# Differential attention inside a tuned two-block kernel: the two maps of a head merged before they are transposed

## The chip, the cores and the metric

The kernel runs on one core of one Trainium2 chip. The metric is the device time of one execution in microseconds; of the kernel before three executions were timed. Engine names: TensorE (PE in the rows, PEld its weight loads), VectorE (DVE), ScalarE (ACT), GpSimd (POOL), SyncE (SP), which issues the weight DMAs.

## The reference

Two model blocks are computed for one sequence of 256 tokens of width 1024, all in fp32. Each block has two layers, and each layer is a feed-forward part, a mixer and another feed-forward part, with a root-mean-square norm ahead of each. The mixers are: pooling with block attention (twice), a gated delta rule with retention, and dilated attention with differential attention. Only the last is touched here:

```python
cq, ck, cv, dq, dk, dv = split_cols(h @ w_in, IN1_SPLITS)          # six widths of 512
cq = apply_rope(cq.reshape(B, S, DIL_HEADS, DIL_DH), cos128, sin128) * DIL_DH ** -0.5
ck = apply_rope(...)
o_c = dilated_attention(cq, ck, cv)                                 # 4 heads of 128
q1, q2, k1, k2 = ...                                                # 4 heads, each with two q and two k of width 64
attn = softmax(q1 k1^T, causal) - lam * softmax(q2 k2^T, causal)
o_d = attn @ dv                                                     # 4 heads of 128
o_d = rmsnorm(o_d, diff_norm) * (1.0 - lambda_init)
return concatenate([o_c, o_d]) @ w_out
```

So a differential head has two softmax maps and one value product of their difference. `lam` is a scalar made of four learned vectors.

## The kernel before

The weights are far larger than the on-chip memory and are streamed: 1 MB pieces of 128 x 2048, through three slots. A product in fp32 is made of three fp32r matmuls: ScalarE writes the high part of a piece (`split_hi`, w_hi), VectorE subtracts it from the piece to get the low part (`split_lo`, w_lo), and TensorE multiplies high by high, low by high and high by low (`three`, L1655 to L1657). While TensorE works on piece p of a mixer, `ahead(n0 + p)` on ScalarE and on VectorE splits piece p + 2. ScalarE's split waits until TensorE has used up piece p - 1, VectorE's waits for ScalarE's. A piece of the input product is two groups (`tt` 0 and 1, the two tiles of 128 tokens) of 12 matmuls.

The order of the work is written out by hand, engine by engine. Each engine runs its own list of instructions in order, and semaphores tie the lists together. In `dil_diff` there are sixteen pieces: twelve for the input product (`chunk_piece`; two pieces each for dq, dk, dv, cq, ck, cv) and four for the output product (`product`). Small attention steps are put between the groups of matmuls of pieces 6 to 11 (`with_tile`, counted by `step`) and of the output product (`between`, counted by `slot`).

A differential map goes this way: scores on TensorE for the two maps of a pair (`scores_of_pair`, L1878, fp32 matmuls with 64 rows); scale and mask on VectorE, which also makes it an SBUF map, and the negated row maxima (`soft`, L1515, L1518, L1519); exp in place on ScalarE with the row sums (`exp_map`, L594); three transposes of 128 x 128 on TensorE (`turn_probs`, L1887; a map is 128 x 384, since the upper right quarter of the causal 256 x 256 is left out); a copy of these to SBUF on ScalarE (`take_probs`, L602); the value products on TensorE (`values`, L1898, L1900, L1901). All eight maps of the four heads go through all of it, one by one, with two buffers. When the two maps of a head are through, VectorE scales both products by the reciprocal row sums, the second also by minus lambda, and adds them (`take_pair`, L1386 to L1393, six operations). ScalarE squares the head (`square_head`), VectorE and GpSimd make the reciprocal root (`head_mean_square`, `head_rstd`), VectorE norms it (`norm_head`, L1420). The rotation of dq, dk and ck is four VectorE operations (`rope`, L1504 to L1507); that of cq is four GpSimd operations (`rotate_cq`, L371 to L380). `take` (L586) evicts a finished 512-wide chunk of the input product on ScalarE. At the first step of piece 11 TensorE transposes the first two normed heads (`turn_pair`, L1860), and then the rotated ck (`turn_heads`, L1852).

Of the kernel before, what the change touches and what calls it, by code (L numbers as in the profile page):

```python
# [72 lines left out]
def build(nc, program, t):  # L73
# [16 lines left out]
    with ExitStack() as ctx:  # L90
# [63 lines left out]
        cq_steps = sem("cq_rotation_steps")  # L154
# [38 lines left out]
        exp_done = sem("exp_done")  # L193
        pt_done = sem("probs_transposed")
# [86 lines left out]
        B = carve(dict(probs=768, probs_t=768, cq=1024, ck=1024, cv=1024, dq=1024, dk=1024, dv=1024, rot=1024, rot_q=1024,  # L281
# [27 lines left out]


# [35 lines left out]
        def _(pool):  # L346
# [22 lines left out]
            def rotate_cq(k):  # L369

                pool.wait_ge(act_evac, evac0[k] + 8)  # L371
                q, rot = heads(B["cq"], P), heads(B["rot_q"], P)
                tab = B["rope_wide"].rearrange("p (c t d) -> p c t d", c=2, t=TT)
                b = lambda v: v.unsqueeze(2).broadcast_to([P, TT, 4, v.shape[2]])
                nc.gpsimd.tensor_tensor(rot[:, :, :, 0:64], q[:, :, :, 64:P], b(tab[:, 1, :, 0:64]), ALU.mult)
                nc.gpsimd.tensor_tensor(rot[:, :, :, 64:P], q[:, :, :, 0:64], b(tab[:, 1, :, 64:P]), ALU.mult).then_inc(cq_steps, 1)
                pool.wait_ge(cq_steps, 1)
                nc.gpsimd.tensor_tensor(q, q, b(tab[:, 0]), ALU.mult).then_inc(cq_steps, 1)
                pool.wait_ge(cq_steps, 2)
                nc.gpsimd.tensor_tensor(q, q, rot, ALU.add).then_inc(cq_ready, 1)  # L380

# [40 lines left out]
            for k in range(norms):  # L422
# [15 lines left out]
                if program[k] == "dil_diff":  # L438
                    rotate_cq(k)
                    for h in range(4):  # L440
                        head_rstd(head_norm0[k] + h, 2, 2 * h)
# [5 lines left out]
        def _(act):  # L447
# [141 lines left out]
            def exp_map(g, i):  # L589

                act.wait_ge(max_ready, g + 1)
                pr = A["probs"][:, (g % 2) * 384:(g % 2) * 384 + 384]
# [23 lines left out]
            def pool_attn(k, i):  # L616
                n0, e0, g0 = first_piece[k], evac0[k], map0[k]
                u, q, kk, v = (tok(A[name]) for name in ("u", "q", "k", "v"))
                for p in range(PIECES["pool_attn"]):
# [24 lines left out]
                    for step in steps_of(p, 9, 0):  # L644
                        if 2 <= step < 10:
                            take_probs(g0 + step - 2)
                        if step < 8:
                            exp_map(g0 + step, step)
# [144 lines left out]
            def dil_diff(k):  # L793
                n0, g0, c0 = first_piece[k], map0[k], turned0[k]
                order = ("dq", "dk", "dv", "cq", "ck", "cv")
                d4, sq = heads(B["diff"], P), B["sq"].rearrange("p (n w) -> p n w", w=P)
                def square_head(h):
# [6 lines left out]
                for p in range(PIECES["dil_diff"]):  # L804
# [12 lines left out]
                    for step in steps_of(p, 6, 1):  # L817
                        if 2 <= step < 10:
                            take_probs(g0 + step - 2)
                        if step < 8:  # L820
                            exp_map(g0 + step, step)
# [11 lines left out]
                    if p == 11:  # L833
                        act.wait_ge(ot_done, o_turn0[k] + 2)
                        pair_high(7, second_half)
                        exp_map(g0 + 8, 0)
                        exp_map(g0 + 9, 1)
                    if p == 12:
                        take_probs(g0 + 9)
                        exp_map(g0 + 10, 2)  # L840
                        exp_map(g0 + 11, 3)
                    if p == 13:
                        take_probs(g0 + 11)
# [68 lines left out]
        def _(dve):  # L912
# [457 lines left out]
            def dil_diff(k):  # L1370
# [11 lines left out]
                def take_pair(h):  # L1382

                    dve.wait_ge(pv_done, g0 + 2 * h + 2)
                    i = 2 * h
                    link(nc.vector.reciprocal(expsum[:, 1, :, i:i + 2], expsum[:, 0, :, i:i + 2]))  # L1386
                    second = expsum[:, 1, :, i + 1]
                    link(nc.vector.tensor_scalar(second, second, lam[:, 5:6], None, ALU.mult))
                    for tt in range(TT):
                        prod = B["prod"][:, tt * P:(tt + 1) * P]  # L1390
                        link(nc.vector.tensor_scalar(prod, bank[7][:, tt * 256 + P:tt * 256 + 256],
                                                     expsum[:, 1, tt, i + 1:i + 2], None, ALU.mult))
                        ins = nc.vector.scalar_tensor_tensor(out=d4[:, tt, h], in0=bank[7][:, tt * 256:tt * 256 + P],  # L1393
                                                             scalar=expsum[:, 1, tt, i:i + 1], in1=prod, op0=ALU.mult, op1=ALU.add)
                    ins.then_inc(o_ready, 1)


# [26 lines left out]

                last = PIECES["dil_diff"] - 1
                for p in range(last + 1):
                    if p == 13:
                        take_round(g0 + 9, 0, 2, x4[:, :, 0])
                    if p == 14:
                        pair_low(bt0[k] + 3, 5, first_half)  # L1430
                    if 6 <= p < 10:
                        soft(g0 + 2 * p - 11, 0.125, B["mask"])
                    if p not in (11, last):
                        ahead(n0 + p)
                    if p == 1:
# [1156 lines left out]
```

## Time and profile before

| | us |
|---|---|
| median of 3 runs (2046.03 to 2046.18) | 2046.17 |
| the profiled execution | 2046.47 |
| its span in the profile | 2044.4 |
| TensorE busy | 2033.6 (99%) |
| VectorE busy | 1619.0 (79%) |
| ScalarE busy | 1003.1 (49%) |
| GpSimd busy | 67.8 (3%) |

The span is the time from the first to the last instruction that the profiler recorded; the execution's own time is 2.1 us longer. The chain that ended last is TensorE's for 97% of the span. The whole of `dil_diff` lies at about 1740 to 1860 us; differential maps are worked on from 1778 to 1818 us. A TensorE instruction's duration in the rows runs to its modelled end and overlaps the next one, so what a step costs TensorE is read from start to start. The durations of the other engines also overlap a little where nothing is waited for.

### The profile page before, as it was taken

The page shows a single profiled execution, that of the slowest core. Times are in us where ns is not written, and L with a number is a line of the kernel's source. Part 1 is how long each engine was busy: PE and PEld are TensorE (multiplying, and loading weights), DVE is VectorE, ACT ScalarE, POOL GpSimd, SP SyncE. Part 2 cuts the span into 40 slices and gives each one's busy share as a digit, 9 for nine tenths or more (in the row PEclk, how much of TensorE's full clock was granted, in tenths as well). Part 3 has the DMA queues.
Part 4 walks back from the last instruction along what each step waited for, and adds up shares of the span by engine and source line. Part 5 has one row for each costly group of instructions (what it writes and reads, how often), then busy time and mean ns, then how long its engine had stood idle before and what let it go on. Part 6 is the DMA issues. An engine that isn't in the chain of part 4 may idle for free.

```text
span 2044.4 us, 26897 instructions
## 1 busy us (share of the span) xinstructions
PE 2033.6 (99%) x9622; PEld 1691.1 (83%) x9622; DVE 1619.0 (79%) x2703; ACT 1003.1 (49%) x1189; POOL 67.8 (3%) x87
## 2 busy tenths in 40 slices
PE   9999999999999999999999999999999999999998
PEld 7888888888888888888888889888888888888887
DVE  7888767888888866787888888858888888777887
ACT  5445554444544455454454446355444544665443
POOL 0000100000000010000001000010000000020000
PEclk9999999999999999999999999999999999999999
DMA  6754544655465454455547554235554654434553
GB/s 237 285 187 165 192 146 157 211 200 185 185 256 201 169 195 146 152 209 202 185 166 254 193 185 158 92 123 185 188 201 184 219 193 181 172 142 171 191 197 110
DMA packets 54190, 376.62 MB, mean 184 GB/s; under 512 B 6416, under 2 KB 6560, under 8 KB 9440
## 3 DMA queue, kind: packets, MB, share of 16 engines
q1 hardware_dynamic: 51264, 364.67, 49.5%
q0 software_dynamic: 2560, 10.55, 1.6%
q8 instruction: 53, 0.87, 0.2%
q10 hardware_dynamic: 288, 0.33, 0.0%
q14 instruction: 25, 0.20, 0.0%
HBM read 374.47 MB, written 1.05 MB: 184 GB/s over the span
## 4 chain that ended last, share of the span: by engine, by line
PE 97%; ACT 1%; DVE 1%; issue 0%; DMA 0%; SPq 0%; POOL 0%; POOLq 0%; DVEq 0%; ACTq 0%
PE bank L1655 30%; PE bank L1657 30%; PE bank L1656 30%; PE bank L1664 1%; PE bank L2097 1%; PE bank L2105 1%; PE bank L1878 1%; PE bank L2175 0%; PE bank L1852 0%; PE bank L2177 0%; PE bank L2176 0%; PE bank L1887 0%; DVE w_lo L938 0%; PE bank L1898 0%; PE bank L2128 0%
## 5 line engine op out<-in xcount | busy, mean ns | idle before, releaser
L938 DVE TENSOR_TENSOR w_lo<-w_raw,w_hi 128x2048 fp32r<-128x2048 f32 x344 | 787.6, 2292 | 185.0 <-ACT w_hi L465 116.3
L1655 PE MATMUL bank<-w_hi,xt_hi 128*128 128x512 f32 x1888 | 744.9, 395 | 1.5 <-DVE w_lo L938 1.1
L1657 PE MATMUL bank<-w_hi,xt_lo 128*128 128x512 f32 x1888 | 735.9, 390 | 0.0
L1656 PE MATMUL bank<-w_lo,xt_hi 128*128 128x512 f32 x1888 | 735.0, 389 | 0.0
L1002 DVE STREAM_TRANSPOSE mix<-hid 32x128 f32<-32x128 f32 x1408 | 425.7, 302 | 18.3
L1655 PEld LDWEIGHTS bank<-w_hi,xt_hi 128*128 128x128 f32 x1888 | 354.6, 188 | 75.6 <-issue 3.0
L1657 PEld LDWEIGHTS bank<-w_hi,xt_lo 128*128 128x128 f32 x1888 | 354.3, 188 | 75.2
L1656 PEld LDWEIGHTS bank<-w_lo,xt_hi 128*128 128x128 f32 x1888 | 354.8, 188 | 70.8 <-issue 0.2
L465 ACT ACTIVATE w_hi<-w_raw 128x2048 fp32r<-128x2048 f32 x176 | 335.2, 1912 | 146.3 <-PE bank L1657 137.6
L539 ACT ACTIVATE w_hi<-w_raw 128x2048 fp32r<-128x2048 f32 x168 | 320.8, 1910 | 150.8 <-PE bank L1657 150.8
L1655 PE MATMUL bank<-w_hi,ht_hi 128*128 128x512 f32 x608 | 236.7, 389 | 0.0
L1657 PE MATMUL bank<-w_hi,ht_lo 128*128 128x512 f32 x608 | 236.5, 389 | 0.0
L1656 PE MATMUL bank<-w_lo,ht_hi 128*128 128x512 f32 x608 | 236.5, 389 | 0.0
L512 ACT ACTIVATE gate<-bank,stat 128x256 f32<-128x256 f32 x176 | 83.5, 475 | 283.8 <-PE bank L1657 283.8
L520 ACT ACTIVATE ht_hi<-mix 128x512 fp32r<-128x512 f32 x72 | 45.4, 631 | 198.9 <-PE bank L1657 177.3
L1657 PEld LDWEIGHTS bank<-w_hi,ht_lo 128*128 128x128 f32 x608 | 114.1, 188 | 23.8
L1655 PEld LDWEIGHTS bank<-w_hi,ht_hi 128*128 128x128 f32 x608 | 114.1, 188 | 23.6
L1656 PEld LDWEIGHTS bank<-w_lo,ht_hi 128*128 128x128 f32 x608 | 114.1, 188 | 23.6
L1007 DVE TENSOR_TENSOR ht_lo<-mix,ht_hi 128x512 fp32r<-128x512 f32 x72 | 49.7, 690 | 72.3 <-ACT ht_hi L520 72.3
L990 DVE SCALAR_TENSOR_TENSOR hid<-bank,stat,gate 128x256 f32<-128x256 f32 x176 | 78.1, 478 | 16.9 <-ACT gate L512 16.4
L1655 PE MATMUL bank<-w_hi,bt_hi 128*128 128x512 f32 x224 | 90.4, 404 | 0.0
L1657 PE MATMUL bank<-w_hi,bt_lo 128*128 128x512 f32 x224 | 87.6, 391 | 0.0
(271 smaller groups left out, 1329.8 us busy)
## 6 DMA issues: line engine op xcount, KB each, us to landing
w_raw<-weights_dram SPq DMA_DIRECT2D x345, 1024.0 KB, 4.8
mix<-a_b_gate_dram POOLq DMA_DIRECT2D x4, 1024.0 KB, 15.4
mix<-a_pool_mean_dram POOLq DMA_DIRECT2D x2, 768.0 KB, 7.9
x<-x_dram SPq DMA_DIRECT2D x4, 256.0 KB, 6.0
w_raw<-weights_dram SPq DMA_DIRECT2D x4, 256.0 KB, 5.6
out_dram<-xn SPq DMA_DIRECT2D x3, 256.0 KB, 2.4
mix<-a_pool_w_dram POOLq DMA_DIRECT2D x2, 256.0 KB, 2.9
mix<-g_ret_dram POOLq DMA_DIRECT2D x1, 512.0 KB, 9.3
```

The source lines that it names most:

```text
L465: nc.scalar.activation(w_hi[s][:, :], w_raw[s][:, :], ACT.Copy).then_inc(hi_done, 1)
L512: nc.scalar.activation(gate[:, tt, :], up_bank(c, tt)[:, 0:CH], ACT.Silu, scale=stat[:, 2, tt:tt + 1]).then_inc(gate_ready, 1)
L520: nc.scalar.activation(hidden_parts(c)[0], hid_t.rearrange("p (k q) -> p k q", k=2), ACT.Copy).then_inc(ht_hi_done, 1)
L539: nc.scalar.activation(w_hi[s][:, :], w_raw[s][:, :], ACT.Copy).then_inc(hi_done, 1)
L938: nc.vector.tensor_tensor(w_lo[s][:, :], w_raw[s][:, :], w_hi[s][:, :].bitcast(F32), ALU.subtract).then_inc(lo_done, 1)
L990: nc.vector.scalar_tensor_tensor(out=hid[:, tt, :], in0=up_bank(c, tt)[:, CH:2 * CH], scalar=stat[:, 2, tt:tt + 1], in1=gate[:, tt, :], op ...
L1002: ins = nc.vector.transpose(dst, src)
L1007: nc.vector.tensor_tensor(hidden_parts(c)[1], hid_t.rearrange("p (k q) -> p k q", k=2), hidden_parts(c)[0].bitcast(F32), ALU.subtract).the ...
L1655: nc.tensor.matmul(out, a_hi, b_hi, start=start, stop=False)
L1656: nc.tensor.matmul(out, a_hi, b_lo, start=False, stop=False)
L1657: return nc.tensor.matmul(out, a_lo, b_hi, start=False, stop=stop)
L1664: ins = nc.tensor.transpose(bank[4 + j][:, q * P:(q + 1) * P], src[:, tt, c:c + P], ident[:, :])
```

## The change

Each head's two maps are merged on VectorE after their exps (`merge_pair`, four operations: reciprocals of both row sums; a factor, minus lambda times the first row sum over the second; and two operations that add the second map times the factor to the first, in the first map's place). Only the merged map is transposed, copied and multiplied by the values; the first map's reciprocal row sum is applied when the product is taken out of PSUM, now by ScalarE (`take_pair`, two operations). Maps have four buffers of their own instead of two. VectorE masks both maps of a pair ahead of its split of piece p + 2 and merges behind it. ScalarE exps both maps of a pair and copies the turned map ahead of its split; before, these stood behind the split. The rotation of cq goes from GpSimd to VectorE, three operations in p = 8 and the fourth in p = 9, each ahead of the split. The counts of transposes are renumbered, which also gives the pooled attention's `soft` one more wait on VectorE. The first group below is for all engines, then GpSimd, ScalarE, VectorE and TensorE.

```diff
+maps_merged = sem("maps_of_pair_merged")
...
-B = carve(dict(probs=768, probs_t=768, cq=1024, ck=1024, cv=1024, dq=1024, dk=1024, dv=1024, rot=1024, rot_q=1024,
+B = carve(dict(probs=768, probs_t=768, maps=1536, cq=1024, ck=1024, cv=1024, dq=1024, dk=1024, dv=1024, rot=1024, rot_q=1024,
...
+def probs_of(g):
+    return A["probs"][:, (g % 2) * 384:(g % 2) * 384 + 384]
+def diff_map(m):
+    return B["maps"][:, (m % 4) * 384:(m % 4) * 384 + 384]
...
-    def rotate_cq(k):
-        pool.wait_ge(act_evac, evac0[k] + 8)
-        q, rot = heads(B["cq"], P), heads(B["rot_q"], P)
-        tab = B["rope_wide"].rearrange("p (c t d) -> p c t d", c=2, t=TT)
-        b = lambda v: v.unsqueeze(2).broadcast_to([P, TT, 4, v.shape[2]])
-        nc.gpsimd.tensor_tensor(rot[:, :, :, 0:64], q[:, :, :, 64:P], b(tab[:, 1, :, 0:64]), ALU.mult)
-        nc.gpsimd.tensor_tensor(rot[:, :, :, 64:P], q[:, :, :, 0:64], b(tab[:, 1, :, 64:P]), ALU.mult).then_inc(cq_steps, 1)
-        pool.wait_ge(cq_steps, 1)
-        nc.gpsimd.tensor_tensor(q, q, b(tab[:, 0]), ALU.mult).then_inc(cq_steps, 1)
-        pool.wait_ge(cq_steps, 2)
-        nc.gpsimd.tensor_tensor(q, q, rot, ALU.add).then_inc(cq_ready, 1)
...
-    def exp_map(g, i):
+    def exp_map(g, i, pr):
...
         act.wait_ge(max_ready, g + 1)
-        pr = A["probs"][:, (g % 2) * 384:(g % 2) * 384 + 384]
...
+        def take_pair(r):
+            act.wait_ge(pv_done, g0 + r + 1)
+            for tt in range(TT):
+                ins = nc.scalar.activation(d4[:, tt, r], bank[7][:, tt * 256:tt * 256 + P], ACT.Copy, scale=expsum[:, 1, tt, 2 * r:2 * r + 1])
+            ins.then_inc(o_ready, 1)
...
-                take_probs(g0 + 8)
+                take_probs(g0 + 4)
             if p == 13:
-                take_probs(g0 + 10)
+                take_probs(g0 + 6)
+            if 8 <= p < 11:
+                take_pair(p - 8)
+                square_head(p - 8)
+            if 6 <= p < 10:
+                for m in (2 * (p - 6), 2 * (p - 6) + 1):
+                    exp_map(g0 + m, m, diff_map(m))
+            if 7 <= p < 11:
+                take_probs(g0 + p - 7)
...
                 nc.scalar.activation(B["lam"][:, 2:4], B["lam"][:, 0:2], ACT.Exp).then_inc(lam_exp, 1)
-            for step in steps_of(p, 6, 1):
-                if 2 <= step < 10:
-                    take_probs(g0 + step - 2)
-                if step < 8:
-                    exp_map(g0 + step, step)
-                if step in (5, 7, 9):
-                    square_head((step - 5) // 2)
...
                 turned_qk(c0 + 2, "cqt", 4, B)
+                take_pair(3)
...
-        def take_pair(h):
-            dve.wait_ge(pv_done, g0 + 2 * h + 2)
-            i = 2 * h
+        def merge_pair(r):
+            dve.wait_ge(exp_done, g0 + 2 * r + 2)
+            i = 2 * r
...
             second = expsum[:, 1, :, i + 1]
-            link(nc.vector.tensor_scalar(second, second, lam[:, 5:6], None, ALU.mult))
-            for tt in range(TT):
-                prod = B["prod"][:, tt * P:(tt + 1) * P]
-                link(nc.vector.tensor_scalar(prod, bank[7][:, tt * 256 + P:tt * 256 + 256],
-                                             expsum[:, 1, tt, i + 1:i + 2], None, ALU.mult))
-                ins = nc.vector.scalar_tensor_tensor(out=d4[:, tt, h], in0=bank[7][:, tt * 256:tt * 256 + P],
-                                                     scalar=expsum[:, 1, tt, i:i + 1], in1=prod, op0=ALU.mult, op1=ALU.add)
-            ins.then_inc(o_ready, 1)
+            link(nc.vector.scalar_tensor_tensor(out=second, in0=second, scalar=lam[:, 5:6], in1=expsum[:, 0, :, i], op0=ALU.mult, op1=ALU.mult))
+            for tt, cols in enumerate((slice(0, P), slice(P, 3 * P))):
+                ins = nc.vector.scalar_tensor_tensor(out=diff_map(i)[:, cols], in0=diff_map(i + 1)[:, cols],
+                                                     scalar=expsum[:, 1, tt, i + 1:i + 2], in1=diff_map(i)[:, cols],
+                                                     op0=ALU.mult, op1=ALU.add)
+            ins.then_inc(maps_merged, 1)
+        def soft_diff(m):
+            if m >= 4:
+                dve.wait_ge(pt_done, g0 + m // 2 - 1)
+            soft(g0 + m, 0.125, B["mask"], diff_map(m))
+        def soft_dil(m):
+            dve.wait_ge(pt_done, g0 + m + 3)
+            soft(g0 + 8 + m, DIL_SCALE, B["mask_dil"], probs_of(g0 + 8 + m))
...
+        cq, cq_rot = heads(B["cq"], P), heads(B["rot_q"], P)
+        wide = B["rope_wide"].rearrange("p (c t d) -> p c t d", c=2, t=TT)
+        over_heads = lambda v: v.unsqueeze(2).broadcast_to([P, TT, 4, v.shape[2]])
+        def rotate_cq_parts():
+            dve.wait_ge(act_evac, evac0[k] + 8)
+            nc.vector.tensor_tensor(cq_rot[:, :, :, 0:64], cq[:, :, :, 64:P], over_heads(wide[:, 1, :, 0:64]), ALU.mult)
+            link(nc.vector.tensor_tensor(cq_rot[:, :, :, 64:P], cq[:, :, :, 0:64], over_heads(wide[:, 1, :, 64:P]), ALU.mult))
+            link(nc.vector.tensor_tensor(cq, cq, over_heads(wide[:, 0]), ALU.mult))
+        def rotate_cq_sum():
+            nc.vector.tensor_tensor(cq, cq, cq_rot, ALU.add).then_inc(cq_ready, 1)
...
             if p == 13:
-                take_round(g0 + 9, 0, 2, x4[:, :, 0])
+                take_round(g0 + 5, 0, 2, x4[:, :, 0])
...
             if 6 <= p < 10:
-                soft(g0 + 2 * p - 11, 0.125, B["mask"])
+                soft_diff(2 * (p - 6))
+                soft_diff(2 * (p - 6) + 1)
+            if p == 8:
+                rotate_cq_parts()
+            if p == 9:
+                rotate_cq_sum()
...
                 ahead(n0 + p)
+            if 6 <= p < 10:
+                merge_pair(p - 6)
...
-                if step < 8 and step % 2 == 0:
-                    soft(g0 + step, 0.125, B["mask"])
-                if step in (4, 6, 8, 10):
-                    take_pair((step - 4) // 2)
...
-    def soft(g, scale, mask):
-        pr = A["probs"][:, (g % 2) * 384:(g % 2) * 384 + 384]
+    def soft(g, scale, mask, pr):
...
         if g >= 2:
-            dve.wait_ge(pt_done, g - 1)
+            dve.wait_ge(exp_done, g - 1)
...
-                    soft(g0 + step, 0.125, A["mask"])
+                    if g0 + step >= 2:
+                        dve.wait_ge(pt_done, g0 + step - 1)
+                    soft(g0 + step, 0.125, A["mask"], probs_of(g0 + step))
...
-    def turn_probs(g):
-        pe.wait_ge(exp_done, g + 1)
-        if g >= 1:
-            pe.wait_ge(pt_ready, g)
+    def turn_probs(t, pr):
+        if t >= 1:
+            pe.wait_ge(pt_ready, t)
         for c in range(3):
-            ins = nc.tensor.transpose(bank[6][:, c * P:(c + 1) * P],
-                                      A["probs"][:, (g % 2) * 384 + c * P:(g % 2) * 384 + (c + 1) * P], ident[:, :])
+            ins = nc.tensor.transpose(bank[6][:, c * P:(c + 1) * P], pr[:, c * P:(c + 1) * P], ident[:, :])
...
-        def diff_values(m):
-            values(g0 + m, m % 2, 2, [dv[:, tt, (m // 2) * P:(m // 2 + 1) * P] for tt in range(TT)], r0 + m // 2)
+        def turn_merged_pair(r):
+            pe.wait_ge(maps_merged, r + 1)
+            turn_probs(g0 + r, diff_map(2 * r))
+        def diff_values(r):
+            values(g0 + r, 0, 2, [dv[:, tt, r * P:(r + 1) * P] for tt in range(TT)], r0 + r)
+        def turn_dil(m):
+            pe.wait_ge(exp_done, g0 + 8 + m + 1)
+            turn_probs(g0 + 4 + m, probs_of(g0 + 8 + m))
...
         def dil_values(m):
-            values(g0 + 8 + m, m % 2, 2, [cv[:, tt, m * P:(m + 1) * P] for tt in range(TT)], r0 + 4 + m // 2)
+            values(g0 + 4 + m, m % 2, 2, [cv[:, tt, m * P:(m + 1) * P] for tt in range(TT)], r0 + 4 + m // 2)
...
                 pe.wait_ge(qkt_ready, c0 + 2)
-            if 2 <= step < 10:
-                turn_probs(g0 + step - 2)
-            if 0 <= step < 8 and step % 2 == 0:
+            if step % 2 and 3 <= step < 10:
+                turn_merged_pair((step - 3) // 2)
+            if step % 2 == 0 and 0 <= step < 8:
                 diff_scores(step)
-            if 3 <= step < 11:
-                diff_values(step - 3)
+            if step % 2 == 0 and 4 <= step < 11:
+                diff_values((step - 4) // 2)
...
```

How the instructions stand now, at three places. The names: w_raw, w_hi, w_lo are a piece and its parts, `mix` is the area that holds maps, q, k and v, `bank` is PSUM, expsum holds row sums and their reciprocals, negmax the negated maxima.

VectorE in pieces 6 and 7 (from the split of piece 8 on), before:

```order
L938 TENSOR_TENSOR w_lo<-w_raw,w_hi 128x2048
L1515 SCALAR_TENSOR_TENSOR mix<-bank,mix 128x384
L1518 TENSOR_REDUCE negmax<-mix 128x1
L1519 TENSOR_REDUCE negmax<-mix 128x1
L1515 SCALAR_TENSOR_TENSOR mix<-bank,mix 128x384
L1518 TENSOR_REDUCE negmax<-mix 128x1
L1519 TENSOR_REDUCE negmax<-mix 128x1
L938 TENSOR_TENSOR w_lo<-w_raw,w_hi 128x2048
```

and after:

```order
L940 TENSOR_TENSOR w_lo<-w_raw,w_hi 128x2048
L1388 RECIPROCAL expsum<-expsum 128x2x2
L1390 SCALAR_TENSOR_TENSOR expsum<-expsum,mix 128x2
L1392 SCALAR_TENSOR_TENSOR mix<-mix,expsum 128x128
L1392 SCALAR_TENSOR_TENSOR mix<-mix,expsum 128x256
L1542 SCALAR_TENSOR_TENSOR mix<-bank,mix 128x384
L1545 TENSOR_REDUCE negmax<-mix 128x1
L1546 TENSOR_REDUCE negmax<-mix 128x1
L1542 SCALAR_TENSOR_TENSOR mix<-bank,mix 128x384
L1545 TENSOR_REDUCE negmax<-mix 128x1
L1546 TENSOR_REDUCE negmax<-mix 128x1
L940 TENSOR_TENSOR w_lo<-w_raw,w_hi 128x2048
```

The merge of a pair stands right behind the split and ahead of the next pair's masked maps.

ScalarE between the splits of pieces 8 and 9 and up to the next eviction, before:

```order
L465 ACTIVATE w_hi<-w_raw 128x2048
L594 ACTIVATE mix,expsum<-mix,negmax 128x128
L594 ACTIVATE mix,expsum<-mix,negmax 128x256
L602 ACTIVATE mix<-bank 128x384
L594 ACTIVATE mix,expsum<-mix,negmax 128x128
L594 ACTIVATE mix,expsum<-mix,negmax 128x256
L465 ACTIVATE w_hi<-w_raw 128x2048
```

and after:

```order
L459 ACTIVATE w_hi<-w_raw 128x2048
L587 ACTIVATE mix,expsum<-mix,negmax 128x128
L587 ACTIVATE mix,expsum<-mix,negmax 128x256
L587 ACTIVATE mix,expsum<-mix,negmax 128x128
L587 ACTIVATE mix,expsum<-mix,negmax 128x256
L595 ACTIVATE mix<-bank 128x384
L459 ACTIVATE w_hi<-w_raw 128x2048
L580 ACTIVATE mix<-bank,stat 128x512 x2
```

The split of piece 9 now stands behind two exps of the same pair and behind the copy of the turned map of the pair before.

TensorE in pieces 7 and 8 (steps 3 and 4, the end of the group between them shown by its last three matmuls), before:

```order
L1887 MATMUL bank<-ident_gain,mix 128x128 x3
L1898 MATMUL bank<-mix 128x128
L1900 MATMUL bank<-mix 128x128
L1901 MATMUL bank<-mix 128x128
...
L1655 MATMUL bank<-w_hi,xt_hi 128x512
L1656 MATMUL bank<-w_lo,xt_hi 128x512
L1657 MATMUL bank<-w_hi,xt_lo 128x512
L1887 MATMUL bank<-ident_gain,mix 128x128 x3
L1878 MATMUL bank<-mix 128x128 x2
L1878 MATMUL bank<-mix 128x256 x2
```

and after:

```order
L1915 MATMUL bank<-ident_gain,mix 128x128 x3
...
L1684 MATMUL bank<-w_hi,xt_hi 128x512
L1685 MATMUL bank<-w_lo,xt_hi 128x512
L1686 MATMUL bank<-w_hi,xt_lo 128x512
L1907 MATMUL bank<-mix 128x128 x2
L1907 MATMUL bank<-mix 128x256 x2
L1925 MATMUL bank<-mix 128x128
L1927 MATMUL bank<-mix 128x128
L1928 MATMUL bank<-mix 128x128
```

A step holds a transpose or a value product and no longer both.

## Rows read from the trace of the kernel before

**Rows 1.** Stretches (busy us per engine, granted clock, DMA), then TensorE's waits, 1770 to 1860.
```profile
1778.00:1818.00 40.00, 40.00 (x228) 32.59 (x227) 29.52 (x53) 25.36 (x63) 10.66 (x6) 1.00 0.40 135
...
PE bank L1887 <- ACT mix L594: 0.4, 1, 0.4
```

**Rows 2.** Timeline (start us, duration us, engine, line, operation), TensorE, output product.
```profile
1830.03 0.49 PE L1887 MATMUL bank<-ident_gain,mix 128*128 128x128 f32 x3
...
1830.60 0.39 PE L1656 MATMUL bank<-w_lo,bt_hi 128*128 128x512 f32 x1
1830.83 0.40 PE L1657 MATMUL bank<-w_hi,bt_lo 128*128 128x512 f32 x1
...
1844.00 0.38 PE L1898 MATMUL bank<-mix 128*128 128x128 f32 x2
...
1844.90 0.40 PE L1656 MATMUL bank<-w_lo,ht_hi 128*128 128x512 f32 x1
```

**Rows 3.** Timeline, TensorE, first instruction of steps in the input product.
```profile
1784.61 0.49 PE L1887 MATMUL bank<-ident_gain,mix 128*128 128x128 f32 x3
...
1801.07 0.49 PE L1887 MATMUL bank<-ident_gain,mix 128*128 128x128 f32 x3
...
1805.87 0.49 PE L1887 MATMUL bank<-ident_gain,mix 128*128 128x128 f32 x3
...
1813.40 0.49 PE L1887 MATMUL bank<-ident_gain,mix 128*128 128x128 f32 x3
...
1817.16 0.38 PE L1898 MATMUL bank<-mix 128*128 128x128 f32 x2
...
1821.48 0.60 PE L1860 MATMUL bank<-ident_gain,xn 128*128 128x128 f32 x4
```

**Rows 4.** Timeline, VectorE, 1779 to 1820 us.
```profile
1779.12 0.56 DVE L1515 SCALAR_TENSOR_TENSOR mix<-bank,mix 128x384 f32<-128x384 f32 x1 [1.09 <-PE bank L1878]
...
1780.24 0.55 DVE L1515 SCALAR_TENSOR_TENSOR mix<-bank,mix 128x384 f32<-128x384 f32 x1
...
1784.34 2.29 DVE L938 TENSOR_TENSOR w_lo<-w_raw,w_hi 128x2048 fp32r<-128x2048 f32 x1 [2.90 <-ACT w_hi L465]
1786.55 0.55 DVE L1515 SCALAR_TENSOR_TENSOR mix<-bank,mix 128x384 f32<-128x384 f32 x1
...
1795.00 0.17 DVE L1386 RECIPROCAL expsum<-expsum 128x4 f32<-128x4 f32 x1
...
1795.47 0.35 DVE L1391 TENSOR_SCALAR mix<-bank,expsum 128x128 f32<-128x128 f32 x1
...
1815.85 0.68 DVE L1504 TENSOR_TENSOR mix<-mix 128x512 f32<-128x512 f32 x1
...
1818.43 1.23 DVE L1507 TENSOR_TENSOR mix<-mix 128x1024 f32<-128x1024 f32 x1
1819.58 1.14 DVE L1420 SCALAR_TENSOR_TENSOR xn<-mix,hstat 128x128 f32<-128x128 f32 x4
```

**Rows 5.** Timeline, ScalarE, 1780 to 1831 us.
```profile
1780.36 0.40 ACT L594 ACTIVATE mix<-mix,negmax 128x128 f32<-128x128 f32 x1 [4.66 <-DVE negmax L1519]
...
1781.26 1.24 ACT L586 ACTIVATE mix<-bank,stat 128x512 f32<-128x512 f32 x2
1782.40 1.91 ACT L465 ACTIVATE w_hi<-w_raw 128x2048 fp32r<-128x2048 f32 x1
...
1830.56 0.49 ACT L602 ACTIVATE mix<-bank 128x384 f32<-128x384 f32 x1 [0.37 <-PE bank L1887]
1830.95 1.90 ACT L465 ACTIVATE w_hi<-w_raw 128x2048 fp32r<-128x2048 f32 x1
```

**Rows 6.** Timeline, GpSimd's rotation of cq, and VectorE's split beside it.
```profile
1797.33 1.28 POOL L375 TENSOR_TENSOR mix<-mix 128x512 f32<-128x512 f32 x1 [46.81 <-ACT mix L586]
...
1804.34 2.40 POOL L380 TENSOR_TENSOR mix<-mix 128x1024 f32<-128x1024 f32 x1
...
1799.09 2.93 DVE L938 TENSOR_TENSOR w_lo<-w_raw,w_hi 128x2048 fp32r<-128x2048 f32 x1
```

More of the change, by code:

```diff
@@ L153, in build @@
         table_loaded = sem("act_table_loaded")
-        cq_steps = sem("cq_rotation_steps")
         cq_ready = sem("cq_rotated")
@@ L438, in _ @@
                 if program[k] == "dil_diff":
-                    rotate_cq(k)
                     for h in range(4):
@@ L647, in pool_attn @@
                         if step < 8:
-                            exp_map(g0 + step, step)
+                            exp_map(g0 + step, step, probs_of(g0 + step))
                     if p == 13 or p == 16:
@@ L816, in dil_diff @@
                         nc.scalar.activation(B["lam"][:, 2:4], B["lam"][:, 0:2], ACT.Exp).then_inc(lam_exp, 1)
-                    for step in steps_of(p, 6, 1):
-                        if 2 <= step < 10:
-                            take_probs(g0 + step - 2)
-                        if step < 8:
-                            exp_map(g0 + step, step)
-                        if step in (5, 7, 9):
-                            square_head((step - 5) // 2)
                     if p == 10:
                         turned_qk(c0 + 2, "cqt", 4, B)
+                        take_pair(3)
                         square_head(3)
@@ L835, in dil_diff @@
                         pair_high(7, second_half)
-                        exp_map(g0 + 8, 0)
-                        exp_map(g0 + 9, 1)
+                        exp_map(g0 + 8, 0, probs_of(g0 + 8))
+                        exp_map(g0 + 9, 1, probs_of(g0 + 9))
                     if p == 12:
-                        take_probs(g0 + 9)
-                        exp_map(g0 + 10, 2)
-                        exp_map(g0 + 11, 3)
+                        take_probs(g0 + 5)
+                        exp_map(g0 + 10, 2, probs_of(g0 + 10))
+                        exp_map(g0 + 11, 3, probs_of(g0 + 11))
                     if p == 13:
-                        take_probs(g0 + 11)
+                        take_probs(g0 + 7)
                         act.wait_ge(ot_done, o_turn0[k] + 3)
@@ L1461, in dil_diff @@
                         pair_low(bt0[k], 6, first_half)
-                        soft(g0 + 8, DIL_SCALE, B["mask_dil"])
-                        soft(g0 + 9, DIL_SCALE, B["mask_dil"])
+                        soft_dil(0)
+                        soft_dil(1)
                         pair_low(bt0[k] + 1, 7, second_half)
@@ L1466, in dil_diff @@
                     if p == 12:
-                        soft(g0 + 10, DIL_SCALE, B["mask_dil"])
-                        soft(g0 + 11, DIL_SCALE, B["mask_dil"])
+                        soft_dil(2)
+                        soft_dil(3)
                     if p == 13:
                         pair_low(bt0[k] + 2, 4, beside)
-                        take_round(g0 + 11, 2, 2, x4[:, :, 1])
+                        take_round(g0 + 7, 2, 2, x4[:, :, 1])
                 add_to_x(k, out0[k], 1.0, n0 + last + 2)
@@ L1917, in attend @@
                     elif what == "turn":
-                        turn_probs(g0 + h)
+                        pe.wait_ge(exp_done, g0 + h + 1)
+                        turn_probs(g0 + h, probs_of(g0 + h))
                     else:
@@ L2394, in between @@
                     if slot == 1:
-                        turn_probs(g0 + 8)
+                        turn_dil(0)
                     if slot == 2:
-                        turn_probs(g0 + 9)
+                        turn_dil(1)
                         dil_scores(2)
@@ L2404, in between @@
                     if slot == 4:
-                        turn_probs(g0 + 10)
+                        turn_dil(2)
                         dil_values(1)
                     if slot == 5:
-                        turn_probs(g0 + 11)
+                        turn_dil(3)
                     if slot == 6:
```

## The prediction

> **What bounds the kernel now.** I read the page's busy shares first: TensorE is busy nearly throughout, so what moves the time is either work taken from TensorE or a wait put on it. Then the table of stretches: over the 40 us in which the differential maps are worked on, TensorE is busy for 40.00 us, VectorE for 29.52 and ScalarE for 25.36, at a granted clock of 1.00; and the list of waits gives TensorE one wait of 0.4 us in the whole stage, for an exp of the dilated part [rows 1]. So before the change every microsecond that TensorE is spared counts in full, and every microsecond that it is made to wait is lost in full: weights are split only two pieces ahead, and TensorE never has a reserve of time to catch up with. The share of VectorE (74%) says nothing yet on whether it can keep pace; for that the order on each engine has to be followed, which is done below.
>
> **What is removed from TensorE.** Each inserted step stands between groups of 12 matmuls. Matmul starts are 0.23 us apart. One set of three transposes costs 1830.60 - 1830.03 - 0.23 = 0.34 us, one set of value products 1844.90 - 1844.00 - 0.23 = 0.67 us [rows 2]. Together 1.01. Four sets of each go (eight maps become four): 4 x 1.01 = 4.04 us, or 0.20% of the run. From a turn with values to the next step it is 1817.16 - 1813.40 = 3.76 us, so a group of 12 takes 3.76 - 1.01 = 2.75; with a pair of scores it is 1805.87 - 1801.07 = 4.80, so scores and group take 3.79 [rows 3].
>
> **What is put in its place, and in what order.** For piece p = 7, 8, 9 VectorE now runs: two masked maps with their maxima, the split of piece p + 2, the merge. ScalarE runs: two exps, the copy of turned maps, the split of piece p + 2. The second exp waits for the second maximum; the copy and ScalarE's half of the split stand behind the exps; VectorE's half waits for ScalarE's; the merge, though its maps were ready long before, stands behind VectorE's half; the next masked map stands behind the merge. That is one closed chain through both engines with nothing parallel in it. Before, one map's maximum was in flight while the other was split, and no transpose waited for anything behind a split.
>
> Its length, all from [rows 4] and [rows 5], start to start:
> - masked map to masked map 1.12 (1779.12 to 1780.24);
> - masked map to its exp 1.24 (1779.12 to 1780.36);
> - exp 0.90 (1780.36 to 1781.26); copy of turned maps 0.39 (1830.56 to 1830.95, with a split behind it as it will be here);
> - ScalarE's split to VectorE's 1.94 (1782.40 to 1784.34); VectorE's split 2.21 (1784.34 to 1786.55);
> - merge: reciprocal and factor 0.47 (1795.00 to 1795.47); the 128-column part 0.27 (four such ops together take 1.14, a little over that apiece with the last one's tail); the 256-column part isn't in the trace. It lies between 0.29 (a quarter of that 1.14, 128 columns) and 0.56 (384 columns, from PSUM). I take 0.45, nearer to the longer row since this one counts to its end. The merge so releases TensorE 0.47 + 0.27 + 0.45 + 0.03 = 1.22 after it starts, and VectorE after 1.10.
>
> The Trainium skill ("VectorE: DVE Perf Modes", on the TRN2 errata) gives (N + 151)/0.96 ns for an fp32 op on two tensors, which is an estimate of 0.42 for 256 columns and would shorten the sum by 0.1 us over three merges. For 128 it gives 0.29, and a quarter of the 1.14 agrees.
>
> A lap is 1.12 + 1.24 + 0.90 + 0.39 + 1.94 + 2.21 + 1.10 = 8.90 us. TensorE wants a lap in 3.09 + 4.46 = 7.55 us now (a turn with its group, then scores, values and group, 3.79 + 0.67). Before it took 4.80 + 3.76 = 8.56 itself. So the relief on TensorE is about what makes the other chain the slower one.
>
> **The schedule.** The first masked map stays at 1779.12. The second exp starts at 1779.12 + 1.12 + 1.24 = 1781.48, ScalarE's split at 1782.38, VectorE's at 1784.32, merge 0 at 1786.53, and the masked map of the next lap at 1787.63. Merge 1 starts 7.80 later at 1795.43 and releases at 1796.65; merge 2 starts at 1804.33 and releases at 1805.55; with 0.13 for the mean square behind it (two columns, less than the reciprocal's 0.17) merge 3 starts at 1813.36 and releases at 1814.58.
> TensorE: scores at 1784.61 as before, turn 0 at 1788.40 (merge 0 is through at 1787.75), next step 1791.49, turn 1 due 1795.95: waits 0.70. Next 1799.74, turn 2 due 1804.20: waits 1.35. Values 2 due 1808.64, but the copy of turn 2 stands behind the exps of maps 6 and 7: 1805.56 + 1.12 + 1.24 + 0.90 = 1808.82, and 0.5 for the copy: waits 0.68. Turn 3 due 1812.74: waits 1.84. Values 3 at 1817.67, against 1817.16 for the last values before [rows 3]. The 4.04 are spent here: the waits so far are 4.57.
>
> Then a last one. Before the change the first transposes of normed heads start 4.32 after the last values (1821.48). They need two heads normed, on VectorE behind the rotation of ck, behind the split of piece 12. ScalarE's part of that stands behind the copy of turn 3: 1814.58 + 0.53 (turn to copy, 1830.03 to 1830.56) + 0.39 = 1815.50, VectorE's at 1817.44, rotation 1819.65, heads 1823.38 (3.73 after it, 1815.85 to 1819.58), done at 1824.52 [rows 2, 4, 5]. TensorE comes at 1821.99 and gets them at 1824.55: waits 2.56. Waits in all 7.13, less 4.04, is 3.1 us; the same by the clock times, 1824.55 - 1821.48 = 3.07. Behind it I count nothing: the second pair of heads is wanted a group of 2.75 and twelve transposes later, about 4 us, and its mean squares, roots and norms are short; what follows is paced by TensorE as before.
>
> **What I cost at nothing.** The rotation of cq, three parts on VectorE in p = 8 (2.58 by the rotation of ck, 1815.85 to 1818.43), stands where VectorE waits for ScalarE's split anyway: parts from 1798.77, that split's release at 1802.12, so 0.77 to spare. The sum (1.15, to 1819.58) in p = 9 has 2.2 to spare. If the cover went they would cost what exceeds it. ScalarE's two scalings and two squares, of 128 columns each, are together at most two exps of 0.90 and fall in its wait for the next maximum, 2.3 by the schedule. The copy of cq moves later than its split, with TensorE needing its banks only two pieces on. Piece 9's weights are ready at 1795.4, TensorE wants them at about 1801; no DMA issue moves near to its need. GpSimd's four operations go: next to them VectorE's split took 2.93 instead of 2.29 [rows 4, 6], and I count 2.29 in each lap. The Trainium skill says the same ("GPSIMD Engine Reference", Key points: GpSimd shares its SBUF interfaces with VectorE and contends with ops of two SBUF inputs), and the trace agrees with 0.64. In the pooled attention VectorE only gets one more wait, for something that has already happened.
>
> **Forecast.** The profiled execution took 2046.47 (span 2044.4, 2.1 around it), the median is 2046.17; the difference of 3.1 goes on either alike: 2049.3 us, slower by 0.15%. Its own range: a 256-column part of 0.29 or 0.56 instead of 0.45 gives -0.5 or +0.3 over three merges; some twenty hand-offs, 0.05 more or less each, give 1.0. 2048.0 to 2050.6.
>
> **Rivals.**
> 1. The full gain, 2046.17 - 4.04 = 2042.1. It needs laps under 7.55, 1.35 less than I add up, and the last chain 2.5 shorter. For it: VectorE is idle a quarter of the stretch. Against: the idle time lies inside the chain. Chance 0.07.
> 2. The gain is eaten but no more, 2046.2. If each lap is 1.0 shorter (7.9), because hand-offs between consecutive operations overlap more than one at a time, the end comes 3.0 earlier. Against: each figure is a start-to-start that includes its hand-off. Chance 0.11.
> 3. Slower still: the three parts of the rotation in p = 8 overrun their 3.35 us (2.58 + 0.77) and delay the split of piece 10, merge 2 and everything behind. From 3.35 on each microsecond costs one. The upper bound is GpSimd's own time for these, 1797.33 to 1804.34, 7.0 us [rows 6]: 3.7 more, 2053.0. Against: VectorE's rotation of ck, of the same shapes, took 2.58. This case stands for anything that hangs on more than 1.0 us in the chain. Chance 0.08.
> The forecast keeps 0.74.
>
> **Numbers.** A measurement of this kernel can tell about 0.2%, 4.1 us, from no change. Slower by more (over 2050.26): rival 3 and the upper end of the forecast, 0.08 + 0.10 = 0.18. Faster by more (under 2042.08): half of rival 1, 0.04. No change: 0.78. The range 2046.0 to 2051.0 holds rival 2 and the forecast and leaves out rival 1 and most of rival 3.
>
> **What would show it.** TensorE's waits, now one of 0.4, would be transposes waiting for merges by about 0.7, 1.3 and 1.8, value products waiting for a copy by 0.7, and transposes of normed heads waiting for VectorE by 2.5; masked maps of even number would start 8.9 us apart. The last values would start at about 1817.6. I am wrong if merges start before VectorE's half of the split has ended, if laps are under 8 us, or if the five waits sum to less than 4 us. The gain itself is wrong if a removed turn and values save less than 1.0.

## The result

| | us |
|---|---|
| changed kernel, median of 12 runs (2049.0 to 2051.34) | 2050.72 |
| before, median of the 12 runs beside it (2046.0 to 2046.84) | 2046.23 |
| ratio, 95% interval | 1.002 (1.0013 to 1.0027) |
| span of the profiled execution after | 2049.0 |

The kernel became slower by 4.5 us (by the interval, 2.7 to 5.5); 3.1 had been forecast. Nine of the twelve runs took 2050.4 to 2051.3 us and three took 2049.0 to 2049.6, so the forecast of 2049.3 met three of them and missed nine by 1.1 to 2.0 us.

### The profile page after: what moved, and what is told of

It is laid out like the page before. It is cut to its first block, busy times and chain, and to the rows that moved or that the text cites. A ratio compares the mean times of both kernels' runs of the same rounds, so it can differ in the third digit from the quotient of the medians.

```text
span 2049.0 us, 26814 instructions
## 1 busy us (share of the span) xinstructions
PE 2031.8 (99%) x9586; PEld 1687.7 (82%) x9586; DVE 1618.0 (79%) x2699; ACT 1004.4 (49%) x1193; POOL 58.7 (3%) x83
## 4 chain that ended last, share of the span: by engine, by line
PE 95%; DVE 2%; ACT 1%; issue 1%; DMA 0%; SPq 0%; POOL 0%; POOLq 0%; DVEq 0%; ACTq 0%
PE bank L1684 29%; PE bank L1686 29%; PE bank L1685 29%; PE bank L1693 1%; DVE w_lo L940 1%; ACT w_hi L459 1%; PE bank L2125 1%; PE bank L2133 1%; PE bank L2203 0%; PE bank L2205 0%; PE bank L2204 0%; PE bank L1881 0%; PE bank L1907 0%; PE bank L1915 0%; PE bank L2156 0%
```

## The profile after

The list of TensorE's waits of the changed kernel (engine and line, what it waited for: total us, times, longest); [rows 1] had one line here, for an exp, which is still the last:

```profile
PE bank L1915 <- DVE mix L1392: 3.2, 3, 1.6
PE bank L1889 <- DVE xn L1430: 2.4, 1, 2.4
...
PE bank L1925 <- ACT mix L595: 0.4, 1, 0.4
PE bank L1915 <- ACT mix L587: 0.4, 1, 0.4
```

Three transposes wait for merges, one transpose of normed heads waits for VectorE, one value product waits for a copy. The same in time, TensorE's steps that answer to [rows 3]:

```profile
1788.15 0.49 PE L1915 MATMUL bank<-ident_gain,mix 128*128 128x128 f32 x3
...
1796.39 0.55 PE L1915 MATMUL bank<-ident_gain,mix 128*128 128x128 f32 x3 [0.51 <-DVE mix L1392]
...
1805.34 0.55 PE L1915 MATMUL bank<-ident_gain,mix 128*128 128x128 f32 x3 [1.17 <-DVE mix L1392]
...
1809.03 0.49 PE L1925 MATMUL bank<-mix 128*128 128x128 f32 x2 [0.40 <-ACT mix L595]
...
1814.29 0.55 PE L1915 MATMUL bank<-ident_gain,mix 128*128 128x128 f32 x3 [1.56 <-DVE mix L1392]
1817.42 0.38 PE L1925 MATMUL bank<-mix 128*128 128x128 f32 x2
...
1824.33 0.66 PE L1889 MATMUL bank<-ident_gain,xn 128*128 128x128 f32 x4 [2.43 <-DVE xn L1430]
1824.82 1.47 PE L1881 MATMUL bank<-ident_gain,mix 128*128 128x128 f32 x8
...
1830.06 0.60 PE L1889 MATMUL bank<-ident_gain,xn 128*128 128x128 f32 x4
```

And VectorE, two laps of the chain, which answer to [rows 4]:

```profile
1787.37 0.55 DVE L1542 SCALAR_TENSOR_TENSOR mix<-bank,mix 128x384 f32<-128x384 f32 x1
...
1788.49 0.55 DVE L1542 SCALAR_TENSOR_TENSOR mix<-bank,mix 128x384 f32<-128x384 f32 x1
...
1792.91 2.29 DVE L940 TENSOR_TENSOR w_lo<-w_raw,w_hi 128x2048 fp32r<-128x2048 f32 x1 [3.23 <-ACT w_hi L459]
1795.12 0.17 DVE L1388 RECIPROCAL expsum<-expsum 128x4 f32<-128x4 f32 x1
...
1795.59 0.75 DVE L1392 SCALAR_TENSOR_TENSOR mix<-mix,expsum 128x128 f32<-128x128 f32 x2
1796.25 0.55 DVE L1542 SCALAR_TENSOR_TENSOR mix<-bank,mix 128x384 f32<-128x384 f32 x1
...
1801.86 2.29 DVE L940 TENSOR_TENSOR w_lo<-w_raw,w_hi 128x2048 fp32r<-128x2048 f32 x1 [0.84 <-ACT w_hi L459]
...
1805.27 0.55 DVE L1542 SCALAR_TENSOR_TENSOR mix<-bank,mix 128x384 f32<-128x384 f32 x1
```

VectorE stands idle for 3.23 us ahead of its split while a merge whose maps are ready stands behind it. The lap is 1796.25 - 1787.37 = 8.88 us, the next one 1805.27 - 1796.25 = 9.02.

The whole stretch stands 0.26 us earlier than before (first masked map 1778.86 against 1779.12 in [rows 4]), a difference that arose ahead of these pieces. With that added, the starts come out so (the last row's forecast is the step's start in the kernel before, 1825.55, and the shift of 3.07):

| TensorE, start us | forecast | measured + 0.26 |
|---|---|---|
| turn 1 | 1796.65 | 1796.65 |
| turn 2 | 1805.55 | 1805.60 |
| values 2 | 1809.32 | 1809.29 |
| turn 3 | 1814.58 | 1814.55 |
| last values | 1817.67 | 1817.68 |
| first normed heads | 1824.55 | 1824.59 |
| second normed heads | 1828.62 | 1830.32 |

Up to the last wait the schedule holds within 0.05 us. Then 1.7 us come on top, although TensorE waits for nothing there. The table of stretches (busy us of PE, PEld, DVE, ACT, POOL, then the granted clock, the DMA share and GB/s) and TensorE's timeline show what they are:

```profile
1820.00:1824.00 4.00, 1.90 (x9) 1.22 (x7) 3.93 (x8) 1.46 (x7) 0.00 (x0) 1.00 0.74 262
1824.00:1826.00 2.00, 1.68 (x13) 1.68 (x13) 1.21 (x7) 0.00 (x0) 1.36 (x2) 0.82 0.00 0
1826.00:1828.00 2.00, 2.00 (x7) 1.61 (x6) 0.51 (x3) 1.68 (x4) 0.00 (x0) 0.50 0.00 0
1828.00:1830.00 2.00, 2.00 (x8) 1.56 (x8) 0.62 (x1) 2.00 (x2) 0.00 (x0) 0.83 0.00 0
1830.00:1832.00 2.00, 2.00 (x14) 1.83 (x13) 0.56 (x1) 1.44 (x3) 0.00 (x0) 1.00 0.00 0
```

```profile
1826.51 0.63 PE L1685 MATMUL bank<-w_lo,xt_hi 128*128 128x512 f32 x1
1826.94 0.63 PE L1686 MATMUL bank<-w_hi,xt_lo 128*128 128x512 f32 x1
...
1828.90 0.39 PE L1685 MATMUL bank<-w_lo,xt_hi 128*128 128x512 f32 x1
1829.13 0.40 PE L1686 MATMUL bank<-w_hi,xt_lo 128*128 128x512 f32 x1
```

After the wait of 2.43 us the granted clock fell to 0.50 (1.2 instead of 2.4 GHz) for about 3.5 us; matmuls started 0.43 us apart instead of 0.23. From the start of the transposes of ck to that of the second normed heads it took 1830.06 - 1824.82 = 5.24 us, where without the fall it takes 3.64 (first experiment, below).

## Experiments

The theory: one closed chain through ScalarE and VectorE (masked maps, exps, copy, both halves of a split, merge) makes the waits, by the order of instructions alone; and the last and longest wait lets TensorE's clock fall. Rivals: the added operations or the rotation of cq are too slow in themselves; something else than the idle time lowers the clock; TensorE's removed work was not worth its issue time. Experiments 1, 3, 5 and 6 ran side by side with the kernel before at 2046.52 us, experiments 2, 4, 7 and 8 with it at 2046.50; each ratio is to the kernel before of its own group. The changed kernel had run beside 2046.23, so a difference from its 2050.72 is uncertain by some 0.3 us.

**1. Fill the last wait with matmuls.**

```diff
+pe.wait_ge(pt_ready, g0 + 4)
+slot = (n0 + 11) % SLOTS
+for _ in range(10):
+    nc.tensor.matmul(bank[6][:, :], xt_hi[:, 0, 0:P], up_view(w_hi[slot], 0), start=True, stop=True)
 pe.wait_ge(diff_normed, 2)
 turn_pair(xn, 4, 6)
```

> Ten fp32r matmuls of 512 columns (10 x 0.23 = 2.3 us), whose result is overwritten unread, are put on TensorE in front of the wait for the first two normed heads. Theory, the idle wait let the clock fall: the heads come no sooner, TensorE has under 0.3 us of idle time there, the granted clock stays at 1.00 behind it, and the group behind takes 2.75 us and not 4.3: about 1.7 us less than the changed kernel, 2049.0. Rival, the clock falls for another reason (what was done before, or by chance): it still falls, and the time stays at 2050.7. Second rival, the matmuls delay the step: above 2050.7.

Measured: 2049.44 us (2048.91 to 2049.7), ratio 1.0014 (1.0005 to 1.0023). TensorE's timeline:

```profile
1822.01 2.43 PE L2402 MATMUL bank<-w_hi,xt_hi 128*128 128x512 f32 x10
1824.57 0.66 PE L1889 MATMUL bank<-ident_gain,xn 128*128 128x128 f32 x4
1825.06 1.04 PE L1881 MATMUL bank<-ident_gain,mix 128*128 128x128 f32 x8
...
1828.70 0.60 PE L1889 MATMUL bank<-ident_gain,xn 128*128 128x128 f32 x4
```

The heads come as late as in the changed kernel, yet from the transposes of ck to the second normed heads it takes 3.64 us (1828.70 - 1825.06), and all eleven runs lie under 2049.8. Useless work saved 1.3 us at the median, or 1.6 counted from the kernel before beside each (4.5 over it, then 2.9): it was the idle time that cost the clock.

**2. Fill half of it.** The same with `range(5)`.

> As the first experiment with five matmuls instead of ten: TensorE is idle for about 1.3 us before the normed heads instead of 2.4. In the profile of the changed kernel idle stretches of 1.2 and 1.6 us left the clock at 1.00. Theory, a fall needs the long idle stretch: the clock stays, 2049.1 to 2049.4 as with ten. Rival, any idle time at this place lets it fall: 2050.7.

Measured: 2049.30 us (2049.02 to 2049.97), ratio 1.0014 (1.0005 to 1.0023). The wait left is the first row's:

```profile
1824.16 0.66 PE L1889 MATMUL bank<-ident_gain,xn 128*128 128x128 f32 x4 [1.27 <-DVE xn L1430]
1824.66 1.04 PE L1881 MATMUL bank<-ident_gain,mix 128*128 128x128 f32 x8
1828.30 0.60 PE L1889 MATMUL bank<-ident_gain,xn 128*128 128x128 f32 x4
```

With an idle stretch of 1.3 us at the same place the time is that with ten matmuls, and the 3.64 us behind it (1828.30 - 1824.66) are those at full clock: this one did not let the clock fall.

**3. The last chain: ck and two heads ahead of the split.**

```diff
+if p == 10:
+    rotate("ck", 4, tab_wide, P)
+    norm_head(0)
+    norm_head(1)
 if p not in (11, last):
     ahead(n0 + p)
...
-if p == 10:
-    rotate("ck", 4, tab_wide, P)
...
-        if step == 9:
-            norm_head(0)
-            norm_head(1)
```

> VectorE rotates ck and norms the first two heads ahead of its split of piece 12, not behind it. Theory: only the last chain hung on that split; the wait of 2.4 us goes whole, and with it the 1.7 us at half clock: 2050.7 - 4.1 = 2046.6, while the waits for merges stay at 0.5, 1.2 and 1.6. Rival, something behind is next late (the split of piece 12 now ends about 2 us later, or the second pair of heads): 2048 or more. If the clock falls anyway by the earlier waits: 2048.3.

Measured: 2046.89 us (2046.53 to 2047.08), ratio 1.0001 (0.9992 to 1.001). The wait for VectorE's norms is gone from the list, the three waits for merges are there with 3.3 us in all, and nothing came late in place of the one removed. Against the kernel before this is no measurable difference; against the changed one it is 3.8 us.

```profile
1814.85 0.55 PE L1914 MATMUL bank<-ident_gain,mix 128*128 128x128 f32 x3 [1.56 <-DVE mix L1392]
1818.00 0.38 PE L1924 MATMUL bank<-mix 128*128 128x128 f32 x2
...
1822.32 0.60 PE L1888 MATMUL bank<-ident_gain,xn 128*128 128x128 f32 x4
```

**4. The last chain cut at another link: ScalarE's split ahead of the copy.**

```diff
-if 7 <= p < 11:
+if 7 <= p < 10:
     take_probs(g0 + p - 7)
 ahead(n0 + p)
+if p == 10:
+    take_probs(g0 + 3)
```

> One line moves on ScalarE: in p = 10 the split of piece 12 goes ahead of the copy of turn 3 and no longer behind it. Theory: the last chain started at turn 3 only by way of this copy, so VectorE's split of piece 12 comes 2.2 us sooner, the wait for the normed heads shrinks from 2.4 to about 0.3, the clock stays, 2050.7 - 3.8 = 2046.9. Waits for merges stay. Rival, the split of piece 12 waits for something else (its weights, its slot): the wait stays at 2.4, 2050.7.

Measured: 2047.10 us (2046.89 to 2048.82), ratio 1.0004 (0.9995 to 1.0013). Three of the eleven runs took 2047.9 to 2048.8. The profiled one is among them and lost its 0.8 us ahead of these pieces (turn 0 at 1789.04 instead of 1788.15); where the other two lost theirs is not known. The wait for the heads is 0.21 us (profiled execution):

```profile
1823.02 0.66 PE L1891 MATMUL bank<-ident_gain,xn 128*128 128x128 f32 x4 [0.21 <-DVE xn L1432]
```

Two cuts at different links, on two engines, remove nearly the same wait, so both links belong to the chain. The other links are read from the timelines and were not cut one by one.

**5. Merges ahead of the splits.**

```diff
 if p == 9:
     rotate_cq_sum()
+if 6 <= p < 10:
+    merge_pair(p - 6)
 if p not in (11, last):
     ahead(n0 + p)
-if 6 <= p < 10:
-    merge_pair(p - 6)
```

> VectorE merges each pair ahead of the split of piece p + 2, not behind it; all else as in the changed kernel. Theory of the closed chain: merges now fall into VectorE's wait for ScalarE's split, a lap is 7.8 us instead of 8.9, no transpose waits for a merge and no value product for a copy (3.6 us of waits gone), while the last wait stays at about 2.6, behind it the clock falls as before: 2050.7 - 4.6 = 2046.1. If the clock fell because of the sum of the waits and not of the last one alone: 2044.5. Rival, the merge itself or the doubled masked maps are what is slow and not where they stand: waits stay, 2050.7.

Measured: 2045.43 us (2044.31 to 2046.76), ratio 0.9995 (0.9985 to 1.0004). All waits for merges and the wait for the copy are gone, so neither the merge nor the doubled masked maps are too slow in themselves. The last wait stays, and in the profiled execution the clock fell behind it as before (second row: the stretch after it at 0.69):

```profile
1820.33 0.66 PE L1889 MATMUL bank<-ident_gain,xn 128*128 128x128 f32 x4 [2.42 <-DVE xn L1430]
...
1823.00:1826.00 3.00, 3.00 (x10) 2.34 (x10) 0.69 (x1) 3.00 (x4) 0.00 (x0) 0.69 0.00 0
```

The eleven runs spread over 2.4 us, from the value expected with the clock kept (2044.5) to past the one with the fall (2046.1); the filled kernels, without a long wait, spread over 0.8 and 1.0. Three runs lie at 2044.3 to 2044.5, three at 2045.2 to 2045.4, five at 2046.0 to 2046.8. So the fall does not need the earlier waits. That it does not come in full in every execution is only inferred from this spread: one execution was profiled. As a whole the kernel is level with the one before and 5.3 us faster than the changed one.

**6. Both edits (3 and 5).**

> Both edits together: merges ahead of the splits, and ck and two heads ahead of the split of piece 12. Theory: no wait of TensorE is left in these pieces, the clock stays, and the whole 4.04 us of transposes and value products shows: 2046.2 - 4.0 = 2042.2, last values at about 1813.0. Rival, TensorE is paced by something that the chain does not show, so that removed work is not worth its issue time: 2044 or more.

Measured: 2042.28 us (2041.72 to 2042.84), ratio 0.9979 (0.997 to 0.9988). TensorE is busy for all of the 40 us, with four merged maps in place of eight maps. This stretch now reaches about 4 us further into the work:

```profile
1778.00:1818.00 40.00, 40.00 (x212) 31.74 (x211) 33.58 (x62) 27.70 (x72) 1.77 (x2) 1.00 0.38 132
```

This is 4.24 us less than before, where 4.04 had been worked out for the removed transposes and value products. The timelines say the same: from the first scores to the second normed heads the kernel before took 1825.55 - 1778.17 = 47.38 us,

```profile
1778.17 0.93 PE L1878 MATMUL bank<-mix 64*128 64x128 f32 x8
...
1825.55 0.60 PE L1860 MATMUL bank<-ident_gain,xn 128*128 128x128 f32 x4
```

and this one 1822.14 - 1778.75 = 43.39, or 3.99 less:

```profile
1778.75 0.93 PE L1906 MATMUL bank<-mix 64*128 64x128 f32 x8
...
1822.14 0.60 PE L1888 MATMUL bank<-ident_gain,xn 128*128 128x128 f32 x4
```

In the stretch of 40 us VectorE is now busy for 33.58, against 29.52 in [rows 1], and still holds nothing up.

**7. The rotation of cq back on GpSimd.** `rotate_cq` as before on GpSimd, `rotate_cq_parts` and `rotate_cq_sum` not called; all else as changed.

> The rotation of cq goes back to GpSimd, all else as changed. Theory: on VectorE it lay in a wait for ScalarE's split and cost nothing; on GpSimd it runs beside laps 1 and 2 and lengthens VectorE's operations there (a split took 2.93 instead of 2.29 beside it before), so the wait of turn 2 grows by 0.5 to 1.0 and all behind it shifts: 2051.2 to 2051.7. Rival, the rotation on VectorE was in the chain: 0.5 to 2 us faster than the changed kernel.

Measured: 2054.54 us (five runs, 2052.88 to 2055.13), ratio 1.0039 (1.0025 to 1.0052). The direction was right and the size far off. GpSimd started the rotation at 1793.95 instead of 1797.33 [rows 6], because the eviction of cq came sooner, and so a merge ran beside it.

```profile
1793.95 2.23 POOL L384 TENSOR_TENSOR mix<-mix 128x512 f32<-128x512 f32 x1 [43.86 <-ACT mix L595]
1796.14 1.26 POOL L385 TENSOR_TENSOR mix<-mix 128x512 f32<-128x512 f32 x1
1797.48 2.34 POOL L387 TENSOR_TENSOR mix<-mix 128x1024 f32<-128x1024 f32 x1
```

```profile
1795.16 1.03 DVE L1405 SCALAR_TENSOR_TENSOR expsum<-expsum,mix 128x2 f32<-128x2 f32 x1
1796.24 3.87 DVE L1407 SCALAR_TENSOR_TENSOR mix<-mix,expsum 128x128 f32<-128x128 f32 x2
```

The factor took 1.03 us instead of 0.22 and the two parts of merge 1 took 3.87 instead of 0.75, and turn 1 waited 4.44 us instead of 0.51, with TensorE at half clock for the five us behind it:

```profile
1800.16 0.90 PE L1926 MATMUL bank<-ident_gain,mix 128*128 128x128 f32 x3 [4.44 <-DVE mix L1407]
...
1828.03 0.66 PE L1900 MATMUL bank<-ident_gain,xn 128*128 128x128 f32 x4 [2.43 <-DVE xn L1445]
```

```profile
1800.00:1805.00 5.00, 4.84 (x13) 3.97 (x14) 2.26 (x7) 3.62 (x10) 2.34 (x1) 0.50 0.01 2
...
1825.00:1830.00 5.00, 2.57 (x18) 2.06 (x17) 4.17 (x12) 0.60 (x3) 1.36 (x2) 1.00 0.49 200
```

Here the later wait of 2.43 us left the clock at 1.00 in this execution.

**8. The best version.** Both edits, and the last two dilated masked maps ahead of VectorE's split of piece 14.

```diff
+if p == 12:
+    soft_dil(2)
+    soft_dil(3)
 if p not in (11, last):
     ahead(n0 + p)
...
-if p == 12:
-    soft_dil(2)
-    soft_dil(3)
```

> As the version with both edits, and the last two dilated masked maps go ahead of VectorE's split of piece 14, which removes TensorE's wait of 0.4 us for an exp there. Theory: 2042.3 - 0.4 = 2041.9. Rival, the split of piece 14 is next late: 2042.3 or more.

Measured: 2041.58 us (2041.19 to 2042.13), ratio 0.9976 (0.9966 to 0.9986). The wait of 0.4 us for an exp is gone and the profile shows no wait of TensorE in these pieces. It beats the kernel before by 4.9 us and the changed one by 9. Against the version with both edits the gain of 0.7 is too small to be told apart, since the two did not run side by side.

## Why the prediction was right, and where it fell short

- The time: 2050.72 lies inside the stated range of 2046.0 to 2051.0, but 0.1 above the forecast's own range (2048.0 to 2050.6) and above 2050.26, a part that the prediction gave a chance of 0.18. The upper end was made of a longer merge and later hand-offs, and neither came; what came had no term. That the time still lay inside the wider range is luck.
- The saving on TensorE, 4.04 us: right. The version without waits took 4.24 less than before, 3.99 by the timelines.
- The closed chain: right, both in its place and in its links. Laps were 8.88 and 9.02 us, where 8.90 and 9.03 (with the mean square) had been added up. Moving one link, the merge, removed all four waits of the laps; moving either of two links removed the last or all but 0.21 us of it. One remark was off by the prediction's own sums: a lap of 8.90 is longer even than the 8.56 that TensorE took before, so the order alone, without the relief, makes this chain the slower one.
- The price of the merge, not in the trace of before: two parts in 0.75 us, where 0.27 + 0.45 had been taken. The bounds put on it were not needed.
- The five waits: 0.51, 1.17, 0.40, 1.56 and 2.43, 6.07 us in all, forecast 7.13. The forecast counted delays from start to start, the profile counts idle time after a modelled end, 0.13 to 0.28 less each; by starts the two agree within 0.05, as the table shows.
- "Behind it I count nothing" is the step that failed. By the order of instructions it was true. But a wait is not only its own length: this one let TensorE's clock fall, and the transposes of ck and the group behind it together took 5.24 us instead of 3.64, 1.6 more. With the clock kept the kernel took 2049.44, 0.1 from the forecast (2.9 over the kernel before beside it, forecast 3.1). None of the rivals had this mechanism; rival 3 stood for anything that adds more than 1.0 us, and this one lay outside its place and its price.
- The rotation costed at nothing: right on VectorE (parts 1798.48 to 1801.03, next split 1801.86, 0.84 idle between; forecast 0.77). What its move away from GpSimd is worth was missed. The prediction had 0.64 us for a split beside it; beside a merge it is more than 3 us, and putting it back made the kernel 3.8 us slower. The change without this part would have been slower still.
- The order mattered more than the work: the same instructions in another order give 2050.72 or 2042.28 us.

## What to carry to other kernels

When an engine that is always busy is relieved, write out the order on the engines that feed it and add up one lap start to start. An engine with idle time can be the one that holds up the rest if that time lies inside the lap: after the change VectorE was busy for 26.63 of the 40 us (67%) and TensorE waited for it. An operation whose inputs are ready should not be queued behind one that waits; here moving the four operations of each merge was worth 5.3 us. Where a forecast has a wait of TensorE as long as the 2.4 us here, give a case to the clock that it may cost behind it, 1.6 us here.

## What the hardware showed

- TensorE's granted clock fell to half behind an idle stretch of 2.4 us in the profiles of the changed kernel and of experiment 5, and not behind one of the same length in experiment 7. In the wait of 4.4 us there it fell while TensorE was still idle (0.70 in the stretch from 1798 to 1800 us). Idle stretches of 1.2 to 1.6 us left it at 1.00 in every profile. What decides at 2.4 us stays open; it was not tried beyond these.
- VectorE operations on two SBUF inputs ended later beside GpSimd's tensor_tensor, by very different factors: a split took 2.93 us instead of 2.29 [rows 6], a factor of two columns 1.03 instead of 0.22, two merge parts 3.87 instead of 0.75. GpSimd was held up too: its first operation took 2.23 in experiment 7 and 1.28 before, its third 2.34 in experiment 7 and 4.32 before:

```profile
1799.94 4.32 POOL L378 TENSOR_TENSOR mix<-mix 128x1024 f32<-128x1024 f32 x1
```

- In these rows the two engines look as if they took turns. In experiment 7 the factor ends with GpSimd's first operation (1795.16 + 1.03 = 1796.19, 1793.95 + 2.23 = 1796.18), and the merge's second part ends just behind its third (1796.24 + 3.87 = 1800.11, 1797.48 + 2.34 = 1799.82). In the kernel before, GpSimd's third ends 2.24 us behind the split (1799.94 + 4.32 = 1804.26, 1799.09 + 2.93 = 1802.02). So a short VectorE operation lost about what was left of GpSimd's long one. This is read from two executions; no run varied the lengths. VectorE's masked maps, which read PSUM and one SBUF input, kept their 0.55 us beside GpSimd (1800.03 and 1801.13 in experiment 7).
